# Layer 1: two of the scan's projections moved into the neighbourhood attention, its first bias tables loaded earlier

**Profile.** One profiled execution on the slowest core, in us unless ns is written; L12 is line 12 of the kernel. 1 busy time (PEld: TensorE's weight loads), 2 busy tenths in 40 slices (PEclk: granted clock), 3 DMA queues, 4 the chain that ended last, 5 costly groups with the idle time before them and its releaser, 6 DMA issues.

```text
span 2700.8 us, 38910 instructions
## 1 busy us (share of the span) xinstructions
PE 2287.8 (85%) x16421; PEld 1222.4 (45%) x16421; DVE 891.7 (33%) x2126; ACT 461.7 (17%) x995; POOL 251.9 (9%) x264
## 2 busy tenths in 40 slices
PE   4789999788896799999998697799667769888896
PEld 2446556677775223332332375557556622222221
DVE  1035244577635122212222206600365422111123
ACT  1214113212311000000000104503342100000000
POOL 0000000123200511011101200000100030000000
PEclk9899999888897799999999799999778879999998
DMA  7100453000133499999998311021103459999995
GB/s 268 56 32 1 175 191 142 17 3 3 72 117 133 188 389 390 368 375 369 374 379 306 119 58 64 15 62 47 47 3 141 187 221 409 410 410 410 410 409 227
DMA packets 165704, 540.15 MB, mean 200 GB/s; under 512 B 14576, under 2 KB 49840, under 8 KB 159152
## 3 DMA queue, kind: packets, MB, share of 16 engines
q1 hardware_dynamic: 149920, 492.99, 47.4%
q0 software_dynamic: 7008, 24.12, 3.2%
q10 hardware_dynamic: 8624, 20.80, 2.1%
HBM read 519.53 MB, written 18.35 MB: 199 GB/s over the span
## 4 chain that ended last, share of the span: by engine, by line
PE 44%; DMA 7%; DVE 6%; SPq 5%; issue 4%; ACT 3%; POOL 0%; ACTq 0%; DVEq 0%; POOLq 0%
PE bank L470 7%; SPq L2492 5%; DMA arena<-in_moe_w_up_dram 4%; PE bank L2637 4%; PE bank L2670 4%; PE bank L2651 4%; PE bank L500 4%; PE bank L2646 4%; PE bank L2707 3%; PE bank L2678 2%; PE bank L2221 2%; PE bank L2594 2%; PE bank L2619 1%; DVE small L791 1%; PE bank L2607 1%
## 5 line engine op out<-in xcount | busy, mean ns | idle before, releaser
L470 PE MATMUL bank<-arena,ring 128*128 128x384 f32 (+1 forms) x704 | 246.2, 513 | 10.3 <-DVEq L3072 7.5
L470 PEld LDWEIGHTS bank<-arena,ring 128*128 128x128 f32 x704 | 135.2, 193 | 120.8 <-issue 34.3
L2884 DVE TENSOR_TENSOR arena<-arena,bank 128x512 f32<-128x512 f32 x32 | 21.9, 686 | 426.1 <-PE bank L2655 302.6
L461 DVE COPY arena<-bank 128x384 f32<-128x384 f32 (+2 forms) x50 | 26.7, 534 | 358.8 <-PE bank L470 232.8
L2221 PE MATMUL bank<-ring,arena 128*128 128x256 f32 x640 | 140.7, 382 | 1.1 <-DVEq L3072 1.1
L2707 PE MATMUL bank<-arena 128*64 128x512 f32 x512 | 127.7, 608 | 7.1 <-ACT arena L2783 6.5
L2776 ACT ACTIVATE arena<-bank 128x512 f32<-128x512 f32 x32 | 19.1, 597 | 669.9 <-PE bank L2607 402.4
L2221 PEld LDWEIGHTS bank<-ring,arena 128*128 128x128 f32 x640 | 122.1, 192 | 18.2 <-DVEq L3072 1.6
L881 PE MATMUL bank<-arena,ring 128*128 128x384 f32 x384 | 127.1, 489 | 0.6 <-DVEq L3072 0.6
L500 PE MATMUL bank<-ring,arena 128*128 128x256 f32 x512 | 110.8, 379 | 0.0
L2842 DVE TENSOR_TENSOR X<-X,bank 128x512 f32<-128x512 f32 x64 | 44.0, 687 | 189.8 <-PE bank L2594 189.8
(11 more groups left out here) (391 smaller groups left out, 3507.7 us busy)
## 6 DMA issues: line engine op xcount, KB each, us to landing
ring<-in_moe_w_gate_dram SPq DMA_DIRECT2D x91, 1024.0 KB, 16.4
ring<-in_moe_w_up_dram SPq DMA_DIRECT2D x91, 1024.0 KB, 15.2
arena<-in_moe_w_down_dram SPq DMA_DIRECT2D x85, 1024.0 KB, 18.3
ring<-in_w_mod_dram SPq DMA_DIRECT2D x48, 1024.0 KB, 7.0
ring<-in_moe_w_down_dram SPq DMA_DIRECT2D x43, 1024.0 KB, 10.9
arena<-in_moe_w_gate_dram SPq DMA_DIRECT2D x37, 1024.0 KB, 16.1
arena<-in_moe_w_up_dram SPq DMA_DIRECT2D x37, 1024.0 KB, 14.4
ring<-in_odd_w_in_dram SPq DMA_DIRECT2D x16, 1024.0 KB, 5.5
```

What stands on the lines that cost most here:

```text
L470: mm = nc.tensor.matmul(bk[:, 0:b_ - a], lhs(k), rhs(k, a, b_), start=k == 0, stop=k == kb - 1)
```

**Timings so far.**

- measured time, 3 runs: median 2707.95 us, 2705.76 to 2710.35
- span of the profiled execution: 2700.8 us (its own measured time is not listed)
- mean granted TensorE clock: 0.922
- TensorE busy: 2287.8 us, 85% of the span
- VectorE busy: 891.7 us, 33%
- ScalarE busy: 461.7 us, 17%
- GpSimd busy: 251.9 us, 9%

**Reference program.**

```python
def _odd_mixer(u_lat, u_ctx, w_in, rpb, lb, hg_gain, w_out, need_ctx):
    p_lat = _split(u_lat @ w_in, ODD_SPLITS)   # 3*512 attention, then 512 each: q, z0, z1, v, gate
    p_ctx = _split(u_ctx @ w_in, ODD_SPLITS)
    ...
    na_lat = _neighbourhood_attend(q_l, k_l, v_l, k_c, v_c, rpb, na_scale)   # 8 heads of 64

    def hg_prep(p):
        q = _heads(jax.nn.silu(p[1]), HG_HEADS)
        v = _heads(p[4], HG_HEADS)
        dirs = []
        for d in range(2):
            z = _heads(p[2 + d], HG_HEADS).astype(F32)
            lbd = lb[d].reshape(1, HG_HEADS, 1, HG_DK)
            logf = jnp.logaddexp(jnp.log(lbd), jnp.log1p(-lbd) + jax.nn.log_sigmoid(z))
            dirs.append(((1.0 - lbd) * jax.nn.sigmoid(-z), logf))
        return (q, v), tuple(dirs)
    ...
    hg_ctx, hg_lat = _bidirectional(_gla_chunked, sh_c, sh_l, dir_c, dir_l, need_ctx)
    out_lat = jnp.concatenate([na_lat, _gated_rms(hg_lat, hg_gain, p_lat[5])], -1) @ w_out
```

**Modification.** The 20 jobs of `HV` and `SG` leave `hgrn_projections` and become fills of the attention: three at the first step, one at each of the next 15, two at the last. A fill's products go into columns 256 to 511 of bank 7 and ScalarE copies them out. TensorE's order in a step becomes scores, fill, turn, values (before: scores, values, turn). A fill waits for the attention's output copy before it, and the values wait for the fill's copy, as both use bank 7. In `hgrn_projections` the scan's queries move behind the gates z; the first gates are computed beside the query jobs, and the queries' Silu moves into `hgrn_scan`. The tables of heads 0 to 3 are loaded during `na_projections` (two of them into the rows of X that held the context), and some tiles of the attention get other addresses.

```diff
             def pe():
...
                 def values(p):
                     tiles = segments(p)[1] // P
                     nc.tensor.wait_ge(at_pt, bp + p + 1)
                     if p:
                         nc.tensor.wait_ge(at_oc, bp + p)
+                    if fill:
+                        nc.tensor.wait_ge(fl_done, fill["until"](p + 1))
...
                 for p in range(np_ + 1):
                     if p + 1 < np_:
                         front(p + 1)
+                    if fill:
+                        if p > 1:
+                            nc.tensor.wait_ge(at_oc, bp + p - 1)
+                        fill["pe"](p)
+                    if fill and p < np_:
+                        turn(p)
                     if p:
                         values(p - 1)
-                    if p < np_:
+                    if not fill and p < np_:
                         turn(p)
...
             def act():
...
                     if p < np_:
                         if biased(p):
                             plain(p)
+                    if p and fill:
+                        fill["act"](p - 1)
+                    if p < np_:
                         exps(p)
                     if p:
                         turned(p - 1)
+                if fill:
+                    fill["act"](np_)
...
-            project("na_projections", jobs, pool=residual_of_layer_1)
+
+            def pool():
+                for h in range(4):
+                    nc.gpsimd.dma_start(TZ[h], t["rpb_tables"][:, h, :]).then_inc(bias_in[h], 16)
+                residual_of_layer_1()
+
+            project("na_projections", jobs, pool=pool)
...
             def pool():
-                for h in range(NA_H):
-                    if h >= 4:
-                        nc.gpsimd.wait_ge(at_neg, n_at + 2 * LT * (h // 2 - 1))
+                for h in range(4, NA_H):
+                    nc.gpsimd.wait_ge(at_neg, n_at + 2 * LT * (h // 2 - 1))
                     nc.gpsimd.dma_start(TZ[h % 4], t["rpb_tables"][:, h, :]).then_inc(bias_in[h % 4], 16)
 
-            attention("na_attention", pairs, NROW, NPT, NA_SCALE, pool=pool)
+            UT = A(0, KB, TOK)
+            w = t["odd_w_in"][:, 3 * HW:]
+            fills = []
+            for part, tiles, dst in ((3, range(NT), lambda tl: HV[:, tl, :]), (4, range(CT, NT), lambda tl: SG[:, tl - CT, :])):
+                for j in range(2):
+                    idx = chunk(w[:, part * HW + j * CW:part * HW + (j + 1) * CW], KB, CW)
+                    fills += [(idx, tl, dst(tl)[:, j * CW:(j + 1) * CW]) for tl in tiles]
+                    released[idx] = (fl_full, len(fills))
+            fills_at = [3] + [1] * (len(pairs) - 1) + [2]
+            assert sum(fills_at) == len(fills)
...
+            def fill_pe(p):
+                for q in range(until(p - 1), until(p)):
+                    idx, tl, _ = fills[q]
+                    wait_chunk(nc.tensor, idx)
+                    if q:
+                        nc.tensor.wait_ge(fl_done, q)
+                    for k in range(KB):
+                        mm = nc.tensor.matmul(bank[7][:, CW:2 * CW], UT[:, k, tl * P:(tl + 1) * P], slot(idx)[:, k, :],
+                                              start=k == 0, stop=k == KB - 1)
+                    mm.then_inc(fl_full, 1)
+
+            def fill_act(p):
+                for q in range(until(p - 1), until(p)):
+                    nc.scalar.wait_ge(fl_full, q + 1)
+                    nc.scalar.activation(fills[q][2], bank[7][:, CW:2 * CW], ACT.Copy).then_inc(fl_done, 1)
+
+            attention("na_attention", pairs, NROW, NPT, NA_SCALE, pool=pool, fill=dict(pe=fill_pe, act=fill_act, until=until))
...
         def hgrn_projections():
             w = t["odd_w_in"][:, 3 * HW:]
-            jobs = weights_to_features(w[:, 0:HW], HW, lambda f, a, b: HQ[:, f, a - S_CTX:b - S_CTX], LAT)
+            jobs = []
             for d in range(2):
                 z = ZT[:, d, :].rearrange("p (h n) -> p h n", h=H)
                 jobs += weights_to_features(w[:, (1 + d) * HW:(2 + d) * HW], HW, lambda f, a, b, z=z: z[:, f, a:b], ALL)
-            jobs += weights_to_tokens(w[:, 3 * HW:4 * HW], HW, lambda tl, a, b: HV[:, tl, a:b], range(NT))
-            jobs += weights_to_tokens(w[:, 4 * HW:5 * HW], HW, lambda tl, a, b: SG[:, tl - CT, a:b], range(CT, NT))
-            n_q, n_z = H, 2 * 2 * H
-
-            def queries_ready():
-                nc.scalar.activation(HQ, HQ, ACT.Silu)
+            jobs += weights_to_features(w[:, 0:HW], HW, lambda f, a, b: HQ[:, f, a - S_CTX:b - S_CTX], LAT)
+            n_z = 2 * 2 * H
 
             def first_gates():
                 for n in range(2):
                     hgrn_gates(n)
 
-            project("hgrn_projections", jobs, act_after={n_q + 2: queries_ready, n_q + n_z + 2: first_gates})
+            project("hgrn_projections", jobs, act_after={n_z: first_gates})
...
             def act():
+                nc.scalar.activation(HQ, HQ, ACT.Silu)
                 nc.scalar.activation(SG, SG, ACT.Silu)
```

More of the change, by code:

```diff
@@ L644, in program, with attention @@
             sem(f"at_{x}") for x in ("scores", "negmax", "exp", "probs", "turned", "turned_copy", "out", "out_copy"))
-        def attention(name, pairs, row, pt, scale, pool=None):
+        def attention(name, pairs, row, pt, scale, pool=None, fill=None):
             np_ = len(pairs)
@@ L819, in attention @@
             phase(name, pe=pe, act=act, dve=dve, pool=pool)
-        at_raw = sem("at_raw")
+        at_raw, fl_full, fl_done = sem("at_raw"), sem("fl_full"), sem("fl_done")
         SMALL_ATT = SM(4, 8)
@@ L1717, in program @@
         MIXN = A(14336, H, S_LAT)
-        TZ = [A(at, 16 * GRID) for at in (16384, 17408, 23040, 24064)]
-        NROW = [A(18432, TOK), A(19200, TOK), A(21504, TOK), A(22272, TOK)]
+        TZ = [X[:, 0, :], X[:, 1, :], A(16384, 16 * GRID), A(17408, 16 * GRID)]
+        NROW = [A(18432, TOK), A(19200, TOK), A(21504, TOK), A(27648, TOK)]
         NPT = A(19968, 2 * NT, P)
+        HV, SG = A(22528, NT, HW), A(25600, LT, HW)
         def na_projections():
@@ L1754, in pool, with until @@
             def pool():
-                for h in range(NA_H):
-                    if h >= 4:
-                        nc.gpsimd.wait_ge(at_neg, n_at + 2 * LT * (h // 2 - 1))
+                for h in range(4, NA_H):
+                    nc.gpsimd.wait_ge(at_neg, n_at + 2 * LT * (h // 2 - 1))
                     nc.gpsimd.dma_start(TZ[h % 4], t["rpb_tables"][:, h, :]).then_inc(bias_in[h % 4], 16)
-            attention("na_attention", pairs, NROW, NPT, NA_SCALE, pool=pool)
+            UT = A(0, KB, TOK)
[8 more added lines that the diff above has]
+            assert sum(fills_at) == len(fills)
+            def until(p):
+                return sum(fills_at[:p + 1])
+            def fill_pe(p):
[13 more added lines that the diff above has]
+            attention("na_attention", pairs, NROW, NPT, NA_SCALE, pool=pool, fill=dict(pe=fill_pe, act=fill_act, until=until))
         HQ, ZT = A(6144, H, S_LAT), A(16384, 2, H * TOK)
-        HV, SG = A(22528, NT, HW), A(25600, LT, HW)
         OH = A(8192, LT, HW)
```

**Outcome.** Change in run time: -1.0%.

The changed kernel took 2678.89 us (median of 4 runs, 2672.7 to 2683.62) against 2709.15 us for the kernel before, run beside it (4 runs, 2705.76 to 2711.3). The ratio is 0.9898, with a 95% interval of 0.9876 to 0.9920: 27.6 us faster (2709.15 x 0.0102), between 21.7 and 33.6 us. The two medians alone differ by 30.3 us, which lies inside this interval.

The account below looks back on a forecast made before the run. TensorE was to bound the attention: it grows some 46 us against 69 us leaving the projections, a net gain of 22 us or a little more. Forecast 2685 us, between 2676 and 2695 us.

Parts of the forecast that it names:

- TensorE becomes the bound: In the attention, moved jobs need 3.45 us per pair against about 1.3 us of TensorE idle time, so TensorE sets the pace.
- no loop of waits longer than TensorE's work: In an attention step, VectorE's 5.1 us and ScalarE's 3.9 us plus one copy fit inside; no longer loop was found.
- The length of a step: In the attention, 8.1 us of TensorE work, 8.4 us with 0.3 us for handovers; sixteen steps about 134 us.
- Start and end: Attention's first and last step: four extra fills add 15 us, 3.8 us each, less the scores the last steps lack.
- The tables: Before the attention's first bias, the 6.48 us wait for the first tables ends some 4.5 us earlier.
- The shared bank: Bank 7 in the attention: fills wholly on old pair time give 10.2 us; with gates out 8 us, about 2714 us.
- The gates: In the scan's projections, first gates beside the last three query jobs, about 20 us, may stick out a microsecond or two.
- The queries' Silu: In the scan, it falls into the 9.00 us for which ScalarE waits and costs nothing.

**Why the prediction was right, and which terms were off.**

**The main cause.** The kernel became 27.6 us faster (ratio 0.9898, interval 0.9876 to 0.9920) because the 20 moved jobs, as fills, used up TensorE's idle time in the attention. They cost 69.06 us behind it, where TensorE had no gaps, and the attention grew by only 43.76 us when it took them in. That is 25.3 us. In a full step 3.45 us of work went in and the step grew from 5.86 to 7.91 us, by 2.05; the 1.40 us saved, over 14 steps, are 19.6 of the 25.3 us. The earlier tables are about 4. With the tables loaded late again the attention was 4.25 us longer and the kernel still stood at 0.9920 of before; with the early tables and new addresses alone it stood at 0.9988 (0.9975 to 1.0001).

**TensorE becomes the bound: right.** The prediction said that a pair had about 1.3 us of idle time on TensorE and would get 3.45 us of work, so that the sum of TensorE's work would set the step. After the change TensorE is busy 110.86 of 111.20 us in the steps, and VectorE waits 2.57 us per step. The prediction found no loop of waits longer than TensorE's work. With half of each fill's product left out a step fell from 7.91 to 6.19 us, again with no gap on TensorE, so no other loop holds a step above 6.19 us; the kernel took 2643.87 us.

**The length of a step: too long.** The prediction added 0.3 us per step for handovers and came to 8.4 us. The step is 7.91 us: the four pieces follow one another without a wait and each begins some 0.1 us before the recorded end of the one before. Over the 14 full steps this makes the forecast 7 us too long.

**Start and end: too short, which cancelled part of it.** The attention grew by 43.76 us, close to the forecast 46, although the full steps came out 7 us shorter. That closeness is partly luck, because the first and last steps cost more than the prediction's 3.8 us for each extra fill. From the second scores to the first full step are 17.70 us (1644.82 to 1662.52), where its terms give 8.4 + 2 x 3.8 = 16.0. From the last step's first fill to the end are 10.51 us (1780.64 to 1791.15), where the last values alone took 1.98 before (1739.58 to 1741.56), so these two fills cost 8.5 and not 7.6 us. A fill behind a fill takes 4.25 us, 0.56 of them the wait for the copy. At the start TensorE idles 3.81 us before the second scores while the first softmax runs; then its clock is granted at 0.50, the 1.2 GHz level, for 5.7 us. The second scores take 2.93 us, as they did before the change, against 1.56 later, and the first fill takes 5.08 us against 3.72 in a later step. The Trainium skill ("TensorE: Matmul & The Clock Gate", section "What's actually happening") says that a gate halves TensorE's clock when the engine has been idle; the two levels here, 0.50 and 1.00, agree. Some 2 us of the 43.76 stay unplaced, as the prediction does not say what it takes off for the scores that the last steps lack.

**The tables: right in kind, with a slightly smaller share.** The prediction counted 4.5 us for the wait that goes. The first bias came 4.73 us earlier (1.65 instead of 6.38 us after the first matmul), putting the load back cost the attention 4.25 us, and early tables without fills shortened it by 3.3 us.

**The shared bank: right that it costs nothing in a step, and the order is why.** The feared case was a fill laid wholly on the old pair time, with 0.9 us of handover in the open: 10.2 us for a pair and 2714 us in all. (Its own terms give 2714 only without the four extra fills of the first and last step, which it prices at 15 us elsewhere.) The handover exists: two fills in a row, as in the first and last step, stand 0.56 us apart. In a step it is hidden because the turn of the probabilities runs while ScalarE copies the fill out. With TensorE's old order put back (values ahead of the turn) the 0.56 us showed in every step, a step took 8.69 us and the attention 10.4 us more. That is still far from 10.2 us, since even then the fill uses TensorE's idle time. The Trainium skill ("PSUM — Partial Sum Buffer", section "PSUM bank collisions raise a hardware error") asks for semaphores by bank rather than by address, which is what the fill and the values do on bank 7; no run here shows a collision.

**The gates: no cost.** The prediction feared that the first gates, now beside three query jobs instead of twenty value and output gate jobs, would stick out by a microsecond or two. They end at 1898.45 us of the span, 3.0 us before TensorE's last query product ends. The queries' Silu falls into ScalarE's wait in the scan, 7.19 us instead of 9.00, as forecast.

**Not in the sum: the scan.** It was 1.8 us shorter after the change (157.2 to 155.4 us), with a mean granted clock of 0.76 instead of 0.72. This brings the stages to 27.1 us, close to the timed 27.6. The prediction's gain of 22 us "or a little more" lacks these 1.8 us and has the attention's growth 2.2 us too long. The cause of the clock's change was not isolated.

**What to carry to other kernels.**

Work of another stage that is put into a pipelined loop is free only as far as that engine's idle time per step reaches, and from there on it costs its full time: here 3.45 us of work per step went into 1.3 us of idle time, the step grew by 2.05 us, and the gain was about the idle time, not the work moved. Where the moved work shares a buffer with the loop, put an independent piece of the same engine between its end and the next use of the buffer, so that the copy out runs beside it: here that order was worth 0.78 us a step. When a single profile disagrees with the timed ratio, compare the lengths of the stages that the change touches before looking for an effect elsewhere.

**What was not expected of the hardware.**

The scan is a chain of short steps of TensorE, VectorE and ScalarE that wait for one another. TensorE's granted clock in it differed between the programs: 0.72 in the kernel before and in the one with early tables alone (157.2 and 156.8 us), 0.76 to 0.77 in the four kernels with the gates z and queries as the last projections (154.3 to 155.8 us). In the stretch before the scan the clock was 1.00 in both versions, so the level at the scan's entry does not explain it. One execution of each was profiled. That two programs agree on one side and four on the other speaks against chance, but the four also have the queries' Silu in the scan and the values and output gates computed earlier, and no run took these apart. What decides the clock there stays open. The scan of the kernel before and of the changed one:

```profile
1920.90:2078.10 157.20, 94.22 (x2101) 79.72 (x2100) 103.33 (x344) 66.56 (x162) 14.64 (x13) 0.72 0.14 49
```

```profile
1901.50:2056.90 155.40, 90.73 (x2100) 76.38 (x2101) 104.50 (x344) 68.38 (x164) 14.35 (x13) 0.76 0.15 49
```
